# ScalarE and VectorE read z products, gates and memory scores in PSUM instead of a copy in SBUF

### Which function is being tuned?

```python
proj = jnp.einsum('bsd,de->bse', x, w_in)          # x: (4, 8192, 1024), after a layer norm
pool_u, pool_z, dq_, dk_, dv_, diff_z, mq_, mem_z, gates = parts
o_pool = pooled * jax.nn.silu(pool_z)              # z products: pool_z, diff_z, mem_z
o_diff = att.reshape(b, s, 512) * jax.nn.silu(diff_z)   # causal attention, 8 heads, two softmax maps
o_mem = memory_cross_attention(mq, mk, mv).reshape(b, s, 512) * jax.nn.silu(mem_z)
y = jnp.einsum('bsnc,ncd->bsnd', o, w_branch)      # o: the three branches
g = jax.nn.sigmoid((gates + b_gate).reshape(b, s, 3, d))
out = jnp.einsum('bsd,de->bse', jnp.sum(g * y, axis=2), w_out)
x = layer_norm(alpha * x + out)
```

### What does the change do?

For z products, ScalarE's tanh reads PSUM, and VectorE's product reads PSUM as its second operand, so that the first copy and one of two SBUF buffers are gone and the bank is free after the product. For gates and memory scores the kernel could already do this when the planner chose ScalarE; the planner now chooses ScalarE unless it ends more than about 0.7 us later than VectorE would.

```diff
@@ -145,7 +145,7 @@
 
 DVE_TIME = {"ms": 0.6, "mo": 0.6, "msum": 0.12, "mb": 0.6, "pmap": 0.6, "T": 0.6, "mk": 0.33, "mv": 0.6, "y": 0.6, "ET": 0.65,
             "k": 0.6, "v": 0.6, "q": 0.6, "z": 0.6, "mq": 0.6, "u": 0.7, "uh": 0.7, "g": 0.66, "out": 0.6,
-            "z3": 0.6, "pl": 0.6, "ln1": 1.4, "ln3": 1.19, "ln4": 1.19, "ln5": 0.6, "fin1": 1.4, "fin3": 1.19, "fin4": 1.19,
+            "z3": 0.66, "pl": 0.6, "ln1": 1.4, "ln3": 1.19, "ln4": 1.19, "ln5": 0.6, "fin1": 1.4, "fin3": 1.19, "fin4": 1.19,
             "E0": 1.75, "E1": 1.8, "E3": 0.62, "start": 1.6}
 ACT_TIME = {"k": 0.5, "v": 0.5, "q": 0.5, "mq": 0.5, "T": 0.91, "g": 0.585, "ms": 0.57}
 LANDS = {"w": 4.0, "wv": 8.0, "wbr": 4.6, "row": 6.0}
@@ -439,9 +439,9 @@
             if item[0] == "out" and item[3] == 0:
                 at = max(at, self.soonest("wv", 1) + LANDS["wv"] + 0.8)
         if kind in ("g", "uh", "ms", "mo"):
+            at = max(at, self.soonest("f", 1 if item[0] == "g" and item[1] < LAST else 0))
+        if kind == "z":
             at = max(at, self.soonest("f"))
-        if kind == "z":
-            at = max(at, self.soonest("f", 1))
             if item[1] == "dz" and item[2]:
                 at = max(at, d.get(("gated", item[2] - 1, item[3]), 1e9))
         if kind == "z" and item[1] != "dz" and len(self.zs) >= NZS:
@@ -528,7 +528,6 @@
             if kind == "z":
                 if item[1] != "dz":
                     self.zs.append(item)
-                self.take("f", ("zx",) + item[1:], t)
                 self.take("f", ("zt",) + item[1:], t)
             elif kind in ("g", "uh", "mo"):
                 self.take("f", item, t)
@@ -548,7 +547,8 @@
         at, _ = self.lines["dve"].place(t, took)
         if kind in ACT_TIME:
             also, _ = self.lines["act"].place(t, ACT_TIME[kind])
-            if also + ACT_TIME[kind] + self.act_less < at + took:
+            less = -0.7 if kind in ("g", "ms") else self.act_less
+            if also + ACT_TIME[kind] + less < at + took:
                 self.by[item] = "act"
                 return self.book("act", t, item)
         self.by[item] = "dve"
@@ -564,17 +564,18 @@
                 self.release(ring, name, self.t + 0.3)
                 self.final[ring, name] = item
         d = self.done
+        if kind == "z":
+            self.by[item] = "dve"
+            t = self.book("act", self.t + 0.27, ("z2",) + item[1:], 0.5)
+            t = self.book("dve", t + 0.18, ("z3",) + item[1:])
+            self.bank_at[self.bank[item]] = d[("z3",) + item[1:]] = t + 0.2
+            self.release("f", ("zt",) + item[1:], t)
+            return
         rd = self.empty(item, self.t + 0.27)
         act = self.by[item] == "act"
         self.bank_at[self.bank[item]] = rd + 0.2
         d[item] = rd + 0.2
-        if kind == "z":
-            t = self.book("act", rd + 0.18, ("z2",) + item[1:], 0.52)
-            t = self.book("dve", t + 0.18, ("z3",) + item[1:])
-            d[("z3",) + item[1:]] = t + 0.2
-            for b in ("zx", "zt"):
-                self.release("f", (b,) + item[1:], t)
-        elif kind == "g":
+        if kind == "g":
             t = rd
             if not act:
                 t = self.book("act", rd + 0.18, ("g2",) + item[1:], 0.52)
@@ -1134,7 +1135,7 @@
         if old is None:
             return
         kind = old[0]
-        if kind in ("zx", "zt"):
+        if kind == "zt":
             e.wait_ge(dve, nDVE[("z3",) + old[1:]])
         elif kind == "g":
             two = old[3] == NORDER[1] or (old[1] == LAST and old[3] == NORDER[0])
@@ -1168,7 +1169,7 @@
         def take(item):
             k = BANK[item]
             free(k)
-            lain[k] = (P.by[item], ("read", item))
+            lain[k] = ("dve", ("z3",) + item[1:]) if item[0] == "z" else (P.by[item], ("read", item))
             return k
 
         def wait_read(*items):
@@ -1449,8 +1450,8 @@
                     nACT.mark(("exp", s.no, par))
             elif kind == "z2":
                 f_freed(e, ("zt",) + item[1:])
-                e.wait_ge(dve, nDVE["read", ("z",) + item[1:]])
-                e.activation(out=fb[FB[("zt",) + item[1:]]][:, :], in_=fb[FB[("zx",) + item[1:]]][:, :], func=AF.Tanh,
+                e.wait_ge(pe, nPE[("z",) + item[1:]])
+                e.activation(out=fb[FB[("zt",) + item[1:]]][:, :], in_=psum(("z",) + item[1:]), func=AF.Tanh,
                              scale=0.5).then_inc(act, 1)
                 nACT.mark(item)
             elif kind in ("ms", "ms2"):
@@ -1646,12 +1647,6 @@
                 e.wait_ge(pe, nPE[item])
                 e.tensor_copy(out=mvb[:, item[1], :], in_=psum(item)).then_inc(dve, 1)
                 nDVE.mark(("read", item))
-            elif kind == "z":
-                key = ("zx",) + item[1:]
-                f_freed(e, key)
-                e.wait_ge(pe, nPE[item])
-                e.tensor_copy(out=fb[FB[key]][:, :], in_=psum(item)).then_inc(dve, 1)
-                nDVE.mark(("read", item))
             elif kind == "z3":
                 _, what, j, ct = item
                 if what == "dz":
@@ -1666,7 +1661,7 @@
                         e.wait_ge(dve, nDVE["read", ("mo" if old[0] == "mz" else "pmap",) + old[1:]])
                 e.wait_ge(act, nACT[("z2",) + item[1:]])
                 e.scalar_tensor_tensor(out=dst, in0=fb[FB[("zt",) + item[1:]]][:, :], scalar=1.0,
-                                       in1=fb[FB[("zx",) + item[1:]]][:, :], op0=ALU.add, op1=ALU.mult).then_inc(dve, 1)
+                                       in1=psum(("z",) + item[1:]), op0=ALU.add, op1=ALU.mult).then_inc(dve, 1)
                 nDVE.mark(item)
             elif kind == "ms":
                 f_freed(e, item)
```

### What did one profiled run look like?

One profiled execution on the slowest core, in us unless ns is written; L12 is line 12 of the kernel. 1 busy time (PEld: TensorE's weight loads), 2 busy tenths in 40 slices (PEclk: granted clock), 3 DMA queues, 4 the chain that ended last, 5 costly groups with the idle time before them and its releaser, 6 DMA issues.

```text
span 2626.3 us, 66611 instructions; the slowest of 8 cores (2614.2 to 2626.3 us)
## 1 busy us (share of the span) xinstructions
PE 2176.3 (83%) x22232; PEld 1073.8 (41%) x22232; DVE 1292.4 (49%) x2014; ACT 1727.5 (66%) x2081; POOL 528.5 (20%) x536
## 2 busy tenths in 40 slices
PE   4667688899679997799977989888988988888884
PEld 2333344444334443444434444443444444444442
DVE  5463535633764347633466435455453355336424
ACT  1344576677466775677756777767777867777780
POOL 3231213221220122211122111112111112111112
PEclk9778899999899998899989999999999999999996
DMA  8777977887454466334644445445634463453341
GB/s 214 153 178 178 213 162 181 205 169 200 123 147 116 108 191 175 106 116 119 202 112 139 135 140 161 117 117 159 196 97 115 114 185 102 112 163 102 105 136 62
DMA packets 411568, 382.60 MB, mean 146 GB/s; under 512 B 251952, under 2 KB 318896, under 8 KB 405040
## 3 DMA queue, kind: packets, MB, share of 16 engines
q1 hardware_dynamic: 403824, 352.08, 47.5%
q0 software_dynamic: 7424, 26.25, 6.7%
HBM read 336.45 MB, written 83.76 MB: 160 GB/s over the span
## 4 chain that ended last, share of the span: by engine, by line
PE 57%; issue 11%; DVE 11%; ACT 9%; DMA 5%; POOL 4%; SPq 1%; DVEq 1%; ACTq 0%; POOLq 0%
PE ps L1184 33%; PE ps L1257 12%; ACT sb_pt L1446 9%; PE ps L1225 8%; DMA sb_kbuf<-ktd 2%; POOL sb_mvr L1841 2%; POOL sb_mvr L1845 1%; PE ps L1236 1%; DVE sb_fb L1754 1%; DVE sb_stt L1487 1%; DMA vd<-sb_sto 1%; DVE sb_stt L1489 1%; PE ps L1279 1%; DVE sb_fb L1653 1%; DVE sb_row L1623 1%
## 5 line engine op out<-in xcount | busy, mean ns | idle before, releaser
L1446 ACT ACTIVATE sb_pt<-ps,sb_small 128x1024 bf16<-128x1024 f32 (+3 forms) x1604 | 1456.5, 958 | 455.8 <-PE ps L1225 225.2
L1184 PE MATMUL ps<-sb_xTt,sb_wr 128*128 128x512 bf16 x2592 | 674.7, 392 | 46.5 <-DVE sb_sto L1600 9.7
L1257 PE MATMUL ps<-sb_vbuf,sb_pt 128*128 128x65 bf16 x10580 | 482.3, 197 | 68.1 <-DVE sb_maps L1553 52.8
L1257 PEld LDWEIGHTS ps<-sb_vbuf,sb_pt 128*128 128x128 bf16 x10580 | 387.3, 99 | 231.9 <-issue 228.5
L1225 PE MATMUL ps<-sb_QX,sb_kbuf 32*128 32x512 bf16 (+3 forms) x1600 | 289.4, 356 | 109.6 <-ACT sb_pt L1446 88.0
L1225 PE MATMUL ps<-sb_QT,sb_kbuf 32*128 32x512 bf16 (+3 forms) x1608 | 288.8, 353 | 81.3 <-ACT sb_pt L1446 72.7
L1184 PEld LDWEIGHTS ps<-sb_xTt,sb_wr 128*128 128x128 bf16 x2592 | 229.0, 100 | 288.6 <-issue 108.4
L1754 DVE TENSOR_SCALAR sb_fb<-ps,sb_small 128x512 f32<-128x512 f32 x172 | 129.0, 750 | 394.7 <-PE ps L1184 394.6
L1184 PE MATMUL ps<-sb_xT,sb_wr 128*128 128x512 bf16 x768 | 199.4, 396 | 6.8 <-DVE sb_fb L1653 2.6
L1225 PEld LDWEIGHTS ps<-sb_QX,sb_kbuf 32*128 32x128 bf16 x1600 | 81.8, 91 | 282.9 <-issue 281.0
L1184 PE MATMUL ps<-sb_Ot,sb_wbr 128*128 128x512 bf16 x736 | 190.3, 382 | 1.7 <-DVE sb_fb L1762 0.9
(11 more groups left out here) (127 smaller groups left out, 2347.0 us busy)
## 6 DMA issues: line engine op xcount, KB each, us to landing
sb_wr<-wbf_cb SPq DMA_DIRECT2D x412, 256.0 KB, 3.2
sb_kbuf<-ktd SPq DMA_DIRECT2D x218, 128.0 KB, 3.5
sb_vbuf<-vd SPq DMA_DIRECT2D x218, 128.0 KB, 4.3
sb_wbr<-wbf_br SPq DMA_DIRECT2D x64, 384.0 KB, 3.8
sb_row<-x_own SPq DMA_DIRECT2D x32, 512.0 KB, 7.8
sb_row<-x_oth SPq DMA_DIRECT2D x32, 512.0 KB, 5.5
hres<-sb_row SPq DMA_DIRECT2D x32, 512.0 KB, 3.6
sb_wv<-wbf_out SPq DMA_DIRECT2D x16, 1024.0 KB, 7.4
```

Source lines behind the costliest of these rows:

```text
L1184: ins = e.matmul(bank(k, n), lhsT=pairs[i][0], rhs=pairs[i][1], start=(i == 0), stop=(i == len(pairs) - 1))
L1257: ins = e.matmul(ps[:, a0:a0 + VCOL], lhsT=pt[:, t.kt % 2, c * 512 + qb * 128:c * 512 + (qb + 1) * 128], rhs=vb[:, kv, :], start=(s.first ...
L1446: e.activation(out=pt[:, par, :].rearrange("p (c q) -> p c q", c=2)[:, :, t.lo:t.hi], in_=ps[:, 2 * par * 512:(2 * par + 2) * 512].rearran ...
```

### How fast was the old version?

| | |
|---|---|
| median of 3 runs | 2631.29 us (2630.32 to 2633.82) |
| profiled execution | 2627.89 us, span of its slowest core 2626.3 us |
| PE busy | 2176.3 us (83%) |
| ACT busy | 1727.5 us (66%) |
| DVE busy | 1292.4 us (49%) |
| chain that ended last | PE 57%, issue 11%, DVE 11%, ACT 9%, DMA 5% |

### Did it help?

The edit saved 2.7% of the run time.

| | before | after |
|---|---|---|
| median, six runs each | 2632.56 us | 2562.78 us |
| after to before | | 0.973 (95% interval 0.9713 to 0.9747) |
| span of the slowest core in the profile | 2626.3 us | 2564.2 us |
| median span of the cores of each die | 2619.0 and 2619.8 us | 2549.3 and 2544.7 us |
| PE busy, the mean of cores 1 to 5 and 7 | 2178.6 us | 2158.5 us |

The change takes 2.7% off, about 71 us. The forecast was 2608 us with a range from 2580 to 2640, so the direction was right and the size far too small.

What follows compares the result with a forecast made beforehand. The prediction took TensorE as nearly full, its idle time mostly a loop with ScalarE's exponential. From 2631 us it took 33 for earlier starts and added 10 for longer held banks: 2608 us, range 2580 to 2640.

Steps and rivals of the forecast that it cites:

- this loop: From about 100 to 2560 us, score matmuls wait for the softmax exponential to empty PSUM banks: 160.7 us in 229 waits.
- The step that failed: Of ScalarE's 225.1 us of waits for VectorE's copies, 33 us reaches TensorE, a fifth of its wait on the exponential.
- VectorE's freed time: Removing copies of 96 z products and most of 172 gates frees up to 195 us of VectorE, alone worth little.
- The price of the longer held banks: Z products hold their bank 1.5 us instead of 0.69 us, 80 us for 96 products, of which 10 us on TensorE.
- the hop from engine to engine: Between tanh and the second VectorE operation on a z product, about 0.2 us of the 1.5 us bank time.
- The strongest way to slower: Direct readers queue behind exponential pairs, z banks held 176 us more in all, a third stops TensorE: about 2656 us.
- The new order of the plan: The plan of all engines is laid out anew, which can move some microseconds either way.

### Why the prediction had the direction right and the size wrong

**The main cause.** ScalarE works in order. Its tanh of a gate or z product stood ahead of a softmax exponential and waited for VectorE's copy, 225.1 us in all. TensorE in turn waited for that exponential to free the score banks. The direct read takes the copy out of this loop: ScalarE's wait on copies fell from 225.1 to 0.6 us and TensorE's wait for the exponential from 160.7 to 99.4 us, 61 us less and the largest part of the gain of 71 us. The prediction had this loop right. With the same order of work and nearly the same amount of VectorE work, two kernels differ mainly in whether the tanh waits for a copy: the one with the VectorE operations put back but nobody waiting for them took 2589.9 us, the one with the copies back in front of the tanh 2660.8 us, and TensorE's wait for the exponential was 97.8 and 167.0 us. The Trainium skill, "PSUM — Partial Sum Buffer", section "Engine vs sequencer instructions", says that the queues of ScalarE and VectorE are strictly first in, first out; the trace agrees: a tanh that waited 0.90 us for its copy held back the exponential behind it, and the next score matmuls came 3.54 us after the last ones instead of 2.75 us.

**The step that failed** is the estimate that 33 us of ScalarE's 225.1 us of waits reach TensorE, a fifth of TensorE's 160.7 us of waits for the exponential. That wait fell by 160.7 - 99.4 = 61.3 us, almost twice as much (60.6 us on the mean of eight cores). The fifth was worked out from no row. One step of the timeline before hinted at more: the step with the late tanh was 3.54 - 2.75 = 0.79 us longer than its neighbour, about the 0.75 us of one copy. There were 188 waits of this kind (76 and 112). At 0.75 us each, 33 us are 44 of them, and the 61 us that came back are 82. But that count is known only now, and the price varies: 9 us later in the same trace a tanh waited 0.21 us for its copy, and its step lasted 2.85 us, 0.10 us more than a step without one.

**VectorE's freed time, called worth little,** was the second miss, and the sum had no term for it. With 61 us in place of 33 and the rest left as it was, the forecast would have been 2631 - 61 + 10 = 2580 us, the edge of its range; 2562.8 us were measured. What is still missing is busy time. On the cores whose record has every matmul, the mean span fell by 71.7 us: TensorE's waits in all by 48.9 us (407.3 to 358.4), its busy time by 20.1 us for the same 22232 matmuls (2178.6 to 2158.5), and 2.7 us are in neither. With 237 VectorE operations of 0.71 us put back that nobody waits for, the kernel took 2589.9 us, 27 us more than the changed kernel's 2562.8 us. In VectorE's idle time the same operations cost about 15 us, while 237 tiny operations of 0.18 us with the same waits cost nothing that can be told (2562.8 us). So the half idle VectorE was not free. About half of the 27 us shows as a longer busy time of the same matmuls, 2171.9 against 2158.5 us, and the rest as longer waits of TensorE, 374.4 against 358.4 us in all. In VectorE's idle time nearly all of the cost is busy time: 2170.0 us, with 361.8 us of waits. Why matmuls take longer beside more VectorE work stays open.

**The price of the longer held banks** was about right, put at 10 us. All that TensorE waited for VectorE's work on z products was 22.2 us on the mean of eight cores, where it was 8.6 us before, so 14 us more. The 0.2 us in it for the hop from engine to engine was an estimate; the timeline before shows 0.10 us from a copy to its tanh.

**The strongest way to slower,** readers queueing behind exponentials while z banks are held so that a third of 176 us stops TensorE (96 x 1.8 us are 173 us), came about only in its first half. The readers do queue: VectorE waited 164.5 us for the tanh of z products, 47.1 us before. But TensorE waited only the 22.2 us above, not some 60 us. With z products alone read directly, the kernel took 2594.9 us and still gained 1.5%.

**The new order of the plan,** allowed some microseconds either way, does not bring the gain by itself: with the new order and the copies put back the kernel took 2660.8 us, 0.95% more than before the change. What the order adds together with the direct reads was not measured.

**By parts,** direct reads of gates and memory scores alone gave 2588.2 us (0.9819) and those of z products alone 2594.9 us (0.9853). The two gains overlap: 48 and 39 us apart, 71 us together. TensorE's wait for the exponential fell by 39 and 24 us apart and by 61 us together, so it does not overlap; its busy time fell by 16 and 18 us apart and by only 20 us together.

### What carries over to other kernels?

When an engine that works in order stands still for a copy, look at what stands behind in its queue: count the times where that work was ready and a busier engine waits for it, and price them by the difference between steps that have the wait and neighbours that haven't, in more than one place. A guessed share of the total was wrong here by a factor of almost two. Give the freed time of the relieved engine a term as well, if only as a range. A copy out of PSUM that only serves as the input of the next engine's operation can be left out if the bank can be spared for that long; here 96 products that held theirs through two operations instead of one raised TensorE's waits for them by 14 us, and reading them directly still gained 39 us by itself.

### What did the runs show of the hardware?

VectorE's work had a price for TensorE even where hardly anything waited for it. TensorE's busy time for the same 22232 matmuls, as the mean of the cores with complete records in one execution each, goes with VectorE's busy time:

| | VectorE busy | TensorE busy | TensorE's waits | granted clock |
|---|---|---|---|---|
| before | 1292 us | 2178.6 us | 407.3 us | 0.937 |
| copies back in the new order | 1278 us | 2179.9 us | 437.5 us | 0.934 |
| 237 extra VectorE operations of 0.71 us | 1271 us | 2171.9 us | 374.4 us | 0.934 |
| these in VectorE's idle time | 1259 us | 2170.0 us | 361.8 us | 0.936 |
| z products alone direct | 1217 us | 2160.7 us | 391.2 us | 0.941 |
| gates and memory scores alone direct | 1176 us | 2162.3 us | 383.3 us | 0.939 |
| 237 tiny operations | 1153 us | 2162.6 us | 360.4 us | 0.939 |
| after | 1113 us | 2158.5 us | 358.4 us | 0.941 |

Longer waits of TensorE do not explain its longer busy time: with the extra operations in idle time it waited hardly more than after and was busy 11.5 us longer, while with z products alone direct it waited 33 us more and was busy only 2 us longer. The granted clock, the mean of eight cores, is an average over the two levels of 2.4 and 1.2 GHz. It follows VectorE's busy time only loosely: it was 0.937 before and 0.934 with less VectorE work, and the other two runs with the work in idle time had 0.938 and 0.939. So it is not shown that the clock is the way by which VectorE's work reaches TensorE. Cores of one execution differ by up to 14 us in TensorE's busy time, so steps of a few microseconds in this table say nothing.

ScalarE's tanh of 128x512 took 598 ns from PSUM and 630 ns from SBUF, both without a bias tensor; with the bias of the gates it took 688 ns from PSUM. VectorE's product for the memory and pool branches took 686 ns with one operand in PSUM and 734 ns with both in SBUF. The Trainium skill, "VectorE: DVE Perf Modes", section "The TRN2 errata — SBUF-src ops pay a fixed extra latency per instruction", gives ScalarE a smaller fixed cost from PSUM (172 against 224 cycles at 1.2 GHz), by which an estimate would be 43 ns less; this case's trace agrees in the sign, with 32 ns less. For VectorE the same table gives the source in PSUM the larger fixed cost, 120 against 58 cycles, and there this case's trace differs: the product with one operand in PSUM and one in SBUF was 48 ns shorter than the one with both in SBUF, and the measurement decides.
